# A gated delta rule stored by 64-token chunk, with two heads on the two halves of the partitions

**Profile.** How to read it: one execution, slowest core, us unless ns; L and a number is a source line. 1 busy time by engine, 2 the same in 40 slices (tenths; PEclk the granted TensorE clock), 3 DMA queues, 4 the chain that set the end, 5 groups by cost and what they waited for, 6 DMA issues and landing times.

```text
span 398.1 us, 4363 instructions; the slowest of 8 cores (387.5 to 398.1 us)
## 1 busy us (share of the span) xinstructions
PE 352.1 (88%) x1720; PEld 219.2 (55%) x1720; DVE 182.0 (46%) x401; ACT 109.9 (28%) x176; POOL 0.2 (0%) x4
## 2 busy tenths in 40 slices
PE   2799997979597979796969999999987899999995
PEld 2588782656434647575858778687663233333331
DVE  1461434947992477787484555443344111000100
ACT  3347517082232434710222223522211000000000
POOL 0000000000000000000000000000000000000000
PEclk9999999899879899896999999999999888888887
DMA  7999941435508864403006996740999999999951
GB/s 162 250 330 322 310 157 57 157 105 212 195 16 234 293 212 151 156 11 105 2 1 213 324 336 291 270 153 1 314 310 324 346 338 340 345 339 347 338 250 26
DMA packets 13541, 86.04 MB, mean 216 GB/s; under 512 B 1616, under 2 KB 1616, under 8 KB 4176
## 3 DMA queue, kind: packets, MB, share of 16 engines
q1 hardware_dynamic: 13520, 85.75, 64.6%
HBM read 85.48 MB, written 0.26 MB: 215 GB/s over the span
## 4 chain that ended last, share of the span: by engine, by line
PE 69%; DVE 18%; DMA 5%; ACT 4%; issue 2%; SPq 1%; DVEq 0%; ACTq 0%
PE dense L660 26%; PE mixer L669 6%; PE dense L569 6%; DMA ring<-in_stream 5%; PE dense L570 5%; PE dense L571 5%; DVE w_lo L1284 2%; PE dense L634 2%; DVE conv_kv L1365 2%; PE mixer L911 2%; PE mixer L894 2%; PE mixer L667 2%; PE mixer L831 2%; PE mixer L660 2%; DVE slab_G L1504 1%
## 5 line engine op out<-in xcount | busy, mean ns | idle before, releaser
L1284 DVE TENSOR_TENSOR w_lo<-ring,w_hi 128x1024 fp32r<-128x1024 f32 x23 | 28.0, 1224 | 37.8 <-ACT w_hi L982 37.2
L569 PE MATMUL dense<-hT,w_hi 128*128 128x512 f32 x88 | 36.9, 419 | 4.5 <-DVE w_lo L1284 2.4
L660 PE MATMUL dense<-late_ring,slab_G 128*64 128x512 f32 x136 | 36.9, 701 | 0.0
L570 PE MATMUL dense<-hT,w_hi 128*128 128x512 f32 x88 | 35.7, 405 | 0.0
L571 PE MATMUL dense<-hT,w_lo 128*128 128x512 f32 x88 | 35.5, 404 | 0.0
L982 ACT ACTIVATE w_hi<-ring 128x1024 fp32r<-128x1024 f32 (+1 forms) x24 | 24.4, 1020 | 24.7 <-DMA ring<-in_stream 18.7
L660 PE MATMUL dense<-mixers,slab_G 128*64 128x512 f32 x104 | 28.1, 701 | 0.3 <-DVE slab_G L1560 0.3
L669 PE MATMUL mixer<-slab_G 128*128 128x128 f32 x192 | 26.1, 283 | 2.3 <-DVE slab_G L1533 2.3
L669 PEld LDWEIGHTS mixer<-slab_G 128*128 128x128 f32 x192 | 23.0, 191 | 7.3 <-issue 4.3
L569 PEld LDWEIGHTS dense<-hT,w_hi 128*128 128x128 f32 x88 | 17.2, 196 | 13.6 <-issue 6.5
L660 PEld LDWEIGHTS dense<-late_ring,slab_G 128*64 128x64 f32 x136 | 10.9, 156 | 22.8 <-issue 22.8
(11 more groups left out here) (269 smaller groups left out, 517.9 us busy)
## 6 DMA issues: line engine op xcount, KB each, us to landing
ring<-in_stream SPq DMA_DIRECT2D x32, 1024.0 KB, 7.8
late_ring<-in_stream SPq DMA_DIRECT2D x27, 1024.0 KB, 12.7
mixers<-in_stream SPq DMA_DIRECT2D x13, 1024.0 KB, 15.6
ring<-in_stream SPq DMA_DIRECT2D x4, 512.0 KB, 13.3
slab_G<-in_x SPq DMA_DIRECT2D x2, 1024.0 KB, 21.8
mixers<-in_x_T SPq DMA_DIRECT2D x3, 512.0 KB, 12.3
mixers<-in_mem_T SPq DMA_DIRECT2D x1, 1024.0 KB, 18.6
slab_G<-in_mem SPq DMA_DIRECT2D x1, 1024.0 KB, 21.5
```

The source lines that it names most:

```text
L569: pe.matmul(dst, lhs[0], rhs[0], start=first, stop=False)
L570: pe.matmul(dst, lhs[0], rhs[1], start=False, stop=False)
L660: ins = pe.matmul(bank[half_rows(half), 0:n], a, w[:, k, half * n:(half + 1) * n], start=first, stop=last)
L1284: dve.tensor_tensor(low, raw, high.bitcast(F32), ALU.subtract).then_inc(S["low"], 1)
```

**Old kernel.**

- time, median of 3 runs: 401.32 us (400.01 to 402.74)
- the profiled execution: 399.83 us
- its span, slowest core: 398.1 us (the cores: 387.5 to 398.1)
- TensorE, matmuls: busy 352.1 us, 88%
- TensorE, weight loads: busy 219.2 us, 55%
- VectorE: busy 182.0 us, 46%
- ScalarE: busy 109.9 us, 28%
- DMA: 86.04 MB, mean 216 GB/s

**Reference program.**

```python
h   = RMSNorm(x);  proj = h @ W_in          # gdn q|k|v, z, a, b, sb q|k|v, mem q, branch gates
# A: gated DeltaNet, H=4 heads of 128, chunks of 64 tokens
q, k = l2norm(silu(conv(q))) * 128**-0.5, l2norm(silu(conv(k)));  v = silu(conv(v))
beta = sigmoid(b);  g = -exp(a_log) * softplus(a + dt_bias);  gc = cumsum of g within the chunk
lower = strict_lower((k*beta) @ k.T * exp(gc_i - gc_j))                 # 64x64 per head and chunk
t_inv = inverse(eye + lower)
u, w  = t_inv @ (v*beta),  t_inv @ (k*beta*exp(gc))
# in order over the chunks:
v_new = u - w @ state
o     = (q*exp(gc)) @ state + causal(q @ k.T * decay) @ v_new
state = state * exp(gc_last) + (k*exp(gc_last - gc)).T @ v_new
# B: stick-breaking attention over the causal prefix;  C: softmax attention into RMSNorm(mem)
x += (sum over the three branches of sigmoid(gate) * (o_branch @ W_br)) @ W_o
x += relu(RMSNorm(x) @ W_up)**2 @ W_down
```

**Modification.**

**Storage.** A pair of chunks of four heads is now stored by chunk: for chunk c of the pair, heads 0 and 1 lie on partitions 0 to 63 and heads 2 and 3 on partitions 64 to 127. A matrix of one head and chunk is 64x64. In the code a is the partition half, b the head within it, c the chunk, and n = 2c + b the column block. The matrices of a pair take 128 partitions by 256 columns instead of 512 (`pac` and `chunks_of` in place of `pah` and `heads_of`), and `slab_G` has 15 rows instead of 19. Constants and decay factors are laid out to match: masks are 64 columns wide and doubled over the partitions, and `decay_logits`, `decay_sums` and `k_sums_T` write in the new layout; `decay_sums` has two more matmuls and ScalarE an exponential of `gl`, the decay of a whole chunk, which `gdn_gram` took before.

**Products.** `chunks` (L692), `chunks_T` (L698), `tokens_first` (L703) and `factor_rows` replace `four` in the delta rule: eight matmuls for each product, alternating between the partition halves. `chunks` and `chunks_T` contract 64 rows and give 64 rows by 64 columns; `tokens_first` contracts 128 and gives 64 by 128, by a matmul with the identity instead of a transpose. In `gdn_uw`, w (L939) goes from row half a to a bank of its own, and u (L944) is 64x128 in quadrants. `gdn_read` (L957) writes its two column blocks for both halves. `gdn_update` (L974) contracts 128 rows: v_new is kept with zeros for the other half's heads, and two matmuls of 256 columns replace four of 128 columns.

**Elementwise.** The steps of `gdn_gram` on VectorE are 64 and 256 columns wide; its decays of a whole chunk are gone from ScalarE. `inv_*` copies and subtractions are 256 wide. ScalarE writes w and v_new by two copies each.

**Ring and order.** `ring` has a fourth slot. `gdnq` becomes two pieces of one unit, and `q_T` stands between them. `norm_squares` 0 moves behind the first taps; the `ab` bank is emptied by VectorE instead of ScalarE. `decay_sums` has four dense pieces in front instead of two. `memk_norms` moves behind `gdn_gram` 0, and `q_conv` and `q_silu` further back. `FILLED` changes with them.

```diff
-        self.own_stage("gdnq", 4, KT, 0, whole=True)
+        self.own_stage("gdnq", 4, KT, 0)
...
-    step("norm_squares", 0, MT)
     dense(2)
     for j in range(2):
         step("conv_taps", j)
     dense(2)
+    step("norm_squares", 0, MT)
...
     step("silu", 0)
-    dense(2)
+    dense(4)
     step("decay_sums")
-    dense(2)
...
     dense_to("gdnv")
-    step("q_T")
     for j in range(2):
         step("conv_taps", H + j)
+    dense(1)
+    step("q_T")
     dense_to("gdnq")
...
-    step("memk_norms")
...
-    steps[2:2] = [("memk_T", m) for m in range(MT)] + [("silu", 1), ("q_conv",), ("q_silu",)]
+    steps[7:7] = [("q_silu",)]
+    steps[4:4] = [("q_conv",)]
+    steps[2:2] = [("memk_T", m) for m in range(MT)] + [("silu", 1)]
+    steps[1:1] = [("memk_norms",)]
...
-        RING = 3
+        RING = 4
...
+            QUADS = [(c, b, a) for c in range(2) for b in range(2) for a in range(2)]
+
+            def chunks(dst, lhs, rhs):
+                for c, b, a in QUADS:
+                    r, n = half_of(a), 2 * c + b
+                    ins = pe.matmul(dst[r, n, :], lhs[r, n, :], rhs[r, n, :], start=True, stop=True)
+                return ins
+
+            def chunks_T(dst, src):
+                for c, b, a in QUADS:
+                    r, n = half_of(a), 2 * c + b
+                    ins = pe.matmul(dst[r, n, :], src[r, n, :], ident[r, r], start=True, stop=True)
+                return ins
+
+            def tokens_first(dst, src):
+                for c, b, a in QUADS:
+                    ins = pe.matmul(dst[half_of(a), 2 * c + b, :], src[:, 2 * a + b, half_of(c)], ident, start=True, stop=True)
+                return ins
...
-                    four(pah[3], g_C[n], g_T).then_inc(S["inv_X_done"], 1)
+                    chunks(pac[3], g_C[n], g_T).then_inc(S["inv_X_done"], 1)
...
-                    four(pah[2], g_kbg, g_Tt[t % 2]).then_inc(S["g_uw"], 1)
-                    for h in range(H):
-                        pe.matmul(pah[0][:, h, :], g_Tt[t % 2][:, h, :], conv_tile(1, t)[:, h, :], start=h == 0, stop=False,
+                    for c, b, a in QUADS:
+                        r, n = half_of(a), 2 * c + b
+                        ins = pe.matmul(row_tiles[a][:, b, half_of(c)], g_kbg[r, n, :], g_Tt[t % 2][r, n, :],
+                                        start=True, stop=True)
+                    ins.then_inc(S["g_uw"], 1)
+                    for c, b, a in QUADS:
+                        r, n = half_of(a), 2 * c + b
+                        pe.matmul(pah[0][r, n, :], g_Tt[t % 2][r, n, :], conv_tile(1, t)[r, n, :], start=n == 0, stop=False,
                                   skip_group_check=True)
...
-                        for h in range(H):
-                            ins = pe.matmul(pah[2][:, h, :], conv_tile(0, t)[r, h, :], g_vnew[r, h, :], start=True, stop=True)
+                        for b in range(2):
+                            ins = pe.matmul(by_head(pah[2])[:, :, b, :], conv_tile(0, t)[:, 2 * c + b, :], vnew_pairs[:, b, :, :],
+                                            start=True, stop=True)
...
+                elif stage == "ab":
+                    dve.wait_ge(S["piece_done"], p["done"])
+                    dve.wait_ge(S["rows_ready"], 1)
+                    dve.tensor_tensor(ab_rows, src[0:4 * H, :], norm_rows[0:4 * H, :], ALU.mult).then_inc(bank_free[bank], 1)
```

More of the change, by code:

```diff
@@ L128, in own_stage @@
             units.append(len(self.units) - 1)
-            if not whole:
-                self.pieces.append(dict(stage=name, j=0, bank=bank, use=self.bank_uses[bank], k0=k, kts=kts, half=None,
-                                        units=units[-1:], first=opens and k == 0, last=closes and k + kts == total))
-        if whole:
-            self.pieces.append(dict(stage=name, j=0, bank=bank, use=self.bank_uses[bank], k0=0, kts=total, half=None,
-                                    units=units, first=True, last=True))
+            self.pieces.append(dict(stage=name, j=0, bank=bank, use=self.bank_uses[bank], k0=k, kts=kts, half=None,
+                                    units=units[-1:], first=opens and k == 0, last=closes and k + kts == total))
     def pieces_of(self, name):
         return [n for n, p in enumerate(self.pieces) if p["stage"] == name]
-PARAM_COLS = dict(g1=8, gm=8, g2=8, g_gdn=1, g_sbq=1, g_sbk=1, g_mq=1, g_mk=1, conv=CONV * 3 * H, alog=H, dtb=H)
-CONST_NAMES = ["ident", "ones", "neg_ones", "tri_inc", "tri_after", "neg_tri", "fold", "block", "block_tri"] + \
-    [f"join{b}" for b in LEVELS]
+PARAM_COLS = dict(g1=8, gm=8, g2=8, g_gdn=1, g_sbq=1, g_sbk=1, g_mq=1, g_mk=1, conv=CONV * 3 * H, alog=2, dtb=2)
+CONST_NAMES = ["ident", "ones", "neg_ones", "tri_inc", "tri_after", "neg_tri", "fold"]
+CHUNK_NAMES = ["tri", "block", "block_tri"] + [f"join{b}" for b in LEVELS]
 FILLER = ["gate_mem", "memv", "memv", "memv", "memv", "gate_mem", "memv", "memv", "memv", "memv"] + ["sbv"] * 16 + [
@@ L791, in _ @@
                     t = i[0]
-                    rows, gram = pah[3 - 2 * (t % 2)], pah[2 * (t % 2)]
+                    rows, gram = pac[3 - 2 * (t % 2)], pac[2 * (t % 2)]
                     pe.wait_ge(S["factors_ready"], 1)
```

242 lines of the change are left out of this document (147 added, 95 removed), and 4 rows, old and new, of the table FILLED.

**After the run.** New time over old: 0.951, so faster.

| | before | after |
|---|---|---|
| median | 400.66 us (397.25 to 402.74, 4 runs) | 380.47 us (379.12 to 383.68, 4 runs) |
| ratio | | 0.951 (95% interval 0.943 to 0.960) |
| span of the slowest core | 398.1 us (core 5) | 377.3 us (core 7) |
| cores | 387.5 to 398.1 us | 372.5 to 377.3 us |

What follows compares the result with a forecast made beforehand. Waits were taken to bound the front, TensorE's work the recurrence and tail. From a 398.1 us span, gains of 13.0 (front), 2.4 and 0.3 (Gram, solve) and 6.4 (recurrence) left 376.0, a median of 379; range 368 to 394.

Steps and rivals of the forecast that it cites:

- Gram term: Gram steps up to the block solve: smaller VectorE steps gain 2.4 us, the multiply behind the solve 0.3.
- the tail: After the recurrence: unchanged at 97.4 us of TensorE, which still sets the end, so no gain.
- (a): Front: moving norm_squares and the ab copy to VectorE frees a bank earlier, 0.8 us gained.
- (b): Front: four gdnv pieces instead of two ahead of decay_sums cover TensorE's wait there, 2.0 us gained.
- (c): Front: the first half of gdnq ahead of q_T, 5.8 us gained, of which 2 are clock.
- (d): Front: fourth ring slot and split gdnq remove a transfer wait and the half clock behind it, 4.4 us gained.
- Recurrence: Delta-rule stretch: cheaper small products, less the cost of more shape changes and exposed steps, a net gain of 6.4 us.
- second rival: Recurrence: row halves run one behind the other, as a PSUM bank rule says; 17.6 us lost, 397 us, chance 0.14.
- first rival: Memory-key transpose wait costs less, the clock stays up and transfers bound the end: 371 us, chance 0.16.
- waits for ring slots past 230 us: Recurrence and tail: a sign named in advance that would show the forecast wrong.
- single file: Recurrence: short matmuls go one after another at 0.111 us each, 48 us more, 427 us, chance 0.06.
- half-lost front: Front and Gram steps: waits return elsewhere and half the gains are lost, 387 us, chance 0.17.

Runs made afterwards that it cites:

- norms_first: The changed kernel with memk_norms back ahead of gdn_gram 0, as before the change: 374.4 us in one run.
- spread_late: norms_first with ScalarE's four spread copies moved behind the exponential of gdn_gram 2: 369.4 us, ratio 0.934 to the kernel before.
- tail_half_before: The kernel before, without half of the contraction in up and down pieces not last of their stage: 396.8 us, ratio 0.990.
- m_steps: The changed kernel with groups of small matmuls on constants added after its own work; step times were read, the whole time is no measure.
- halves_apart: The changed kernel with each group of eight small matmuls ordered by partition half first, not in turn: 399.9 to 419.2 us, no ratio.
- old_front: The changed storage and products with the earlier front (three ring slots, gdnq whole behind q_T, old order): 398.25 us, ratio 0.990.
- ring3: The changed kernel with three ring slots instead of four: 385.7 us, ratio 0.957 to the kernel before.

**Why the prediction held, point by point.**

That the time fell so near 379 is in part luck. The Gram term was 6 us too good and the tail 5 too bad; had the tail stayed as forecast, the other terms as measured give 398.1 - 15.7 = 382.4 us of span, 385.6 in time.

**Front: right.** (a) was 0.7 us of the 3.5 (TensorE's start of the next piece moved from 68.88 to 67.03, of which 1.1 came from the start-up, where no step of mine was); 1.6 us more are the half clock behind that wait, which I had given as the other end. (b) 1.9 for 2.0. (c) 4.8 for 5.8: TensorE waited 1.46 and 0.29 us where I had 0.5 and 0.5. (d) 4.2 for 4.4, though by the split and not by the slot. Together 14.4 for 13.0 on the slowest core; in the mean of the cores it is 11.8.

**Gram steps: wrong, by 6 us and in sign.** The step that failed is "Walking on: VectorE has 33.5 us of work ... and waits 11" (44.5 in sum, where 44.6 is written). The queue of memk_norms behind gram 0 was foreseen to 0.2 us. In the trace VectorE has 31.4 us of work in that stretch and waits 20.8. Of these, 6.43 are for the values' silu, and 3.20 for w_hi behind the spread copies. I had counted VectorE's queue instruction by instruction and ScalarE's not at all. solve_rows, forecast near 174 us, has its first products at 178.7. norms_first and spread_late gave this back, 6.6 and 3.3 us of the stretch.

**Recurrence: the mechanism and the products right, what stands around them off.** Rows of the chain after the change:

```profile
214.13 0.59 PE mixer L957 x8
...
216.44 0.61 PE mixer L692 x16
217.05 1.06 PE mixer L974 x4
...
219.12 1.08 PE mixer L692 x32
...
222.76 1.02 PE mixer L703 x16
...
233.66 1.04 PE mixer L939 x16
234.69 1.02 PE mixer L944 x16
```

X and P are 0.61 us each, T 0.61, kT and vT 1.02, w 1.04, u 1.02, a read 0.59, an update 1.06 to 1.13. A pair costs 0.6 + 1.2 + 1.8 + 2.0 + 2.1 + 1.2 + 2.2 = 11.1 us with changes of form in it, where my 9.1 had them apart. Thirty-two instructions of 64x64 take 1.08 us and sixteen 0.61: sixteen more cost 0.47, 0.029 each as forecast, and the change is the other 0.14. Fourteen changes of 0.14 are the 2.0 between 9.1 and 11.1. From start to start, with waits taken out, the groups of the delta rule are 49.8 us on the slowest core before and 43.3 after, 6.5 less, where 8.4 less 1.8 for changes was forecast. What missed stands around them. TensorE waits 6.4 us in the stretch instead of 3.7: the term for it was 2.2 (1.2 and 1.0) and is 2.7, most of it in the first pair. The dense pieces fell by 0.5 us and not 1.4, own_gram by 0.5 as forecast, and the attention grew by 0.4. So the gain is 4.7 us on the slowest core and 5.6 in the mean of eight, not 6.4. The update brought nothing: seven take 7.7 us before and 7.5 after, as half of v_new is zeros. The rule on PSUM banks, by which the second rival would hold, did not bite: 0.032 us a step with one bank, 0.035 with two.

**Tail: wrong, by 5 us.** "TensorE still decides" is the step that failed, and its "TensorE's 97.4 us from 300.7 on" did not stay. The last rows of the chain, and the issue on which the end hangs:

```profile
316.86 13.88 PE dense L675 x64
...
338.84 32.36 DMA late_ring<-in_stream
```

```profile
263.10 0.33 SPq L533 DMA_DIRECT2D late_ring<-in_stream  x1
```

Sixty-four instructions take 13.88 us, where the kernel before had 0.265 us each: the full clock against 0.81. TensorE is then ahead of the transfers, and the chain ends through one of them, which landed at 371.2. The load that opens the last 33 units went out at 263.1 us instead of the 256.3 that I had: inv_T 0 came 10.9 us earlier and not 15.7, and the recurrence up to there 2.3 and not 4.4. From there 33 units at 3.19 us end at 368.4, and with a last piece and the output it is 374.6 for a span of 377.3. The first rival had the bound and the clock right, at a gate 7 us earlier than it came; its condition, that the new wait at memk_T 0 costs less, did not hold (5.2 us). I could have seen it: I read the tail on the slowest core only. Of the kernel before, 310 to 380 us, core 0 and core 5:

```profile
310.00:380.00 70.00, 64.38 (x292) 21.59 (x290) 6.29 (x14) 4.64 (x10) 0.00 (x0) 0.98 0.99 336
...
310.00:380.00 70.00, 67.92 (x264) 22.12 (x262) 7.49 (x17) 5.03 (x11) 0.00 (x0) 0.81 1.00 344
```

Core 0 has clock 0.98 and waits, core 5 has 0.81 and is busy 67.9 of 70 us. Both have their DMA busy throughout. Two bounds lay within some 4 us of one another (tail_half_before), and which of them a core met depended on its clock: the four cores at 0.98 to 1.00 wait for loads, the four at 0.81 do not. So the tail's 5.1 us are 2.4 in the mean of the cores. Of the signs named in advance, waits for ring slots past 230 us, one of being wrong, came: 2.5 us of the 7.7 are for `ring`. The last transfer landed 6 us before the end and not 8, with the last piece waiting for it.

**What fell.** The row halves one behind the other (m_steps, halves_apart), the single file (0.029 us a step against 0.111), and the half-lost front (old_front).

That the tail's clock stayed up is measured; why is not settled. old_front, with a front as slow as before, has 0.99 or 1.00 there on all eight cores, so it is not the front that did it. ring3 has it at 0.81 on cores 0 and 1. In both kernels' full tails a core that has it low is busy without a pause there, but a core at a low clock would be, so this settles nothing.

**What to carry to other kernels.**

Small matmuls on quadrants halve their step if neighbours in the queue differ in row half and in column half (0.029 to 0.032 us against 0.061): order them so, and count 0.14 to 0.19 us for each change of form. When a step is moved, walk the queue of every engine that feeds the one you look at, not only that engine's own; a helper's copies that wait for another engine are the ones that hold it. Read the end of a kernel on all its cores, with clock and DMA share side by side: where both are near their bound, a gain in one uncovers the other.

**What was not expected of the hardware.**

- A 64-row matmul with 128 output columns that streams 64 columns takes 0.111 us with one row half, nearly twice what one with 64 output columns takes (0.061), and 0.056 with the halves in turn and each in a bank of its own.
- Two quadrants that differ in both halves write one PSUM bank as fast as two, 0.032 us a step against 0.035, on partitions of their own.
- In the tail of the kernel before, the low clock (0.81) lay on cores 2 to 5, while the other four had 0.98 to 1.00, with the same program at the same time.
